# Reordering the first norms and input loads, and merging the sample attention's matmuls over heads, in an eight-core decoder step

### What is the reference?

```python
def layer(x):                                   # d_model 1024, d_ff 2816
    h = rmsnorm(x, norm_ffn1);  x = x + 0.5 * (silu(h @ wg1) * (h @ wu1)) @ wd1
    z = rmsnorm(x, norm_mix) @ w_in             # q 8x64 | k 2x64 | v 2x64 | u 512 | gv 512
    q, k = rope(q), rope(k)
    a = window_attention(q, k, v, sinks)        # window 128, 8 heads on 2 kv heads
    g = gelu(u) * (tril(w_s) @ rmsnorm(gelu(gv)) + b_s)      # chunks of 128
    x = x + concat(rmsnorm(a), rmsnorm(g)) @ w_out
    h = rmsnorm(x, norm_ffn2);  return x + 0.5 * (silu(h @ wg2) * (h @ wu2)) @ wd2
# sample rows: the same layer, but each of the 128 sequences (4 positions) attends to
# its own 128 cached keys and values (2 kv heads) plus its own new ones; outputs are the
# normed rows, the rolled key/value windows and the gv rows.
```

### What does the change do?

In the start: the mask load is split, so that the identity alone goes first and the four masks go behind the x tiles; the first weight chunk is issued once ScalarE's first instruction is done; x tiles 6 to 11 are issued only when weight chunk 1 has landed; VectorE takes each mean before the gain of the tile ahead; the dummy matmuls go from 512 to 128 columns and the 20 ahead of the first transposes go. The norm steps of the first slot's tiles run one unit nearer to their transposes, and the first units' order is changed. In the sample attention one matmul takes two heads (scores) or four heads (values) that share a cached key or value.

```diff
             if s == 0 and h == 0:
-                order[0:12] = [(c, si) for si in range(2) for c in range(3)] + [(0, 2), (1, 2), (2, 2), (0, 3), (1, 3), (2, 3)]
+                order[0:12] = [(c, si) for si in range(2) for c in range(3)] + [(0, 2), (1, 2), (0, 3), (2, 2), (1, 3), (2, 3)]
...
             if s == 0 and j >= GT:
-                at[s, j] = j - 3
+                at[s, j] = (3, 4, 5, 6, 7, 7)[j - GT]
...
+def preps_due(u, ahead):
+    return [(s, j) for (s, j), at in PREP_AT.items() if at - ahead + (s == 0) == u]
...  (sums: preps(u + 3) becomes preps_due(u, 3); means, powers, scalings alike)
             for b in range(8 * part, 8 * part + 8):
-                for h in range(8):
-                    par, hq = h % 2, h // 2
-                    e.matmul(ps[:, 6 + par, hq * 64 + b:hq * 64 + 64:16], lhsT=kTc[par * 64:par * 64 + 64, b, h // 4, :],
-                             rhs=qT[par * 64:par * 64 + 64, hq, b:64:16], start=True, stop=True, skip_group_check=True)
+                for g in range(2):
+                    for par in range(2):
+                        s4 = ps[:, 6 + par, 0:256].rearrange("p (h q) -> p h q", h=4)
+                        e.matmul(s4[:, 2 * g:2 * g + 2, b:64:16], lhsT=kTc[par * 64:par * 64 + 64, b, g, :],
+                                 rhs=qT[par * 64:par * 64 + 64, 2 * g:2 * g + 2, b:64:16], start=True, stop=True,
+                                 skip_group_check=True)
...
-                for h in range(8):
-                    i = e.matmul(ps[0:65, 4, h * 64 + b:h * 64 + 64:16], lhsT=vaugc[:, b, h // 4, :],
-                                 rhs=PT[:, h % 2, (h // 2) * 64 + b:(h // 2) * 64 + 64:16], start=False,
-                                 stop=(b == 15 and h == 7), skip_group_check=True)
+                for g in range(2):
+                    o5 = ps[0:65, 4, :].rearrange("p (h u q) -> p u h q", h=4, u=2)
+                    p5 = PT[:, 0:2, 0:256].rearrange("p u (h q) -> p u h q", h=4)
+                    i = e.matmul(o5[:, :, 2 * g:2 * g + 2, b:64:16], lhsT=vaugc[:, b, g, :],
+                                 rhs=p5[:, :, 2 * g:2 * g + 2, b:64:16], start=False,
+                                 stop=(b == 15 and g == 1), skip_group_check=True)
...  TensorE
-                e.matmul(bank(7), lhsT=identb, rhs=masks[:, 1:5, :], start=True, stop=True)
+                e.matmul(ps[:, 7, 0:128], lhsT=identb, rhs=identb, start=True, stop=True)
...
-        keep_busy(20)
         for j in range(3):
             norm_transpose(0, j)
-            keep_busy((18, 3, 6)[j])
+            keep_busy((20, 14, 14)[j])
...  ScalarE
-        e.dma_start(out=masks[:, :, :], in_=masks_d.rearrange("p (m q) -> p m q", m=5)).then_inc(S["d_c0"], 16)
+        e.dma_start(out=identb, in_=masks_d[:, 512:640]).then_inc(S["d_c0"], 16)
...
-        e.activation(out=stat[:, 31:32], in_=mhalf[:, :], func=AF.Square)
-        for j in range(GT):
+        e.activation(out=stat[:, 31:32], in_=mhalf[:, :], func=AF.Square).then_inc(S["a_table"], 1)
+        for j in range(4):
             prep_sum(0, j)
-            if j == 4:
-                prep_scale(0, 3)
-        prep_scale(0, 4)
+        prep_scale(0, 3)
+        prep_sum(0, 4)
         for u in range(NU + TAIL):
+            if u < NU and UNITS[u][0] == "gu":
+                gate_tanh(*UNITS[u][1:])
+            if u == 0:
+                prep_sum(0, 5)
+                prep_scale(0, 4)
             if u == 1:
                 prep_scale(0, 5)
-            if u < NU and UNITS[u][0] == "gu":
-                gate_tanh(*UNITS[u][1:])
...  VectorE
         prep_mean(0, 0)
         prep_scale(0, 0)
+        prep_mean(0, 1)
         e.wait_ge(S["d_c0"], 32)
         prep_gain(0, 0)
-        prep_mean(0, 1)
         prep_scale(0, 1)
+        prep_mean(0, 2)
         prep_gain(0, 1)
-        prep_mean(0, 2)
         prep_scale(0, 2)
+        prep_mean(0, 3)
         prep_gain(0, 2)
-        for j in range(3, GT):
-            prep_mean(0, j)
+        prep_mean(0, 4)
         for u in range(NU + TAIL):
             if u == 1:
+                prep_mean(0, 5)
                 prep_gain(0, 3)
...  GpSimd
+        e.wait_ge(S["a_table"], 1)
         load_gu(0)
         prep_rsqrt(0, 0)
         load_gu(1)
...  SyncE
         for gt in range(2 * GT):
+            if gt == GT:
+                e.wait_ge(S["d_gu1"], 16)
             load_x(gt)
```

More of the change, by code:

```diff
@@ L226, in make_squares @@
             no["fin", FIN_AT[u - 1]] = len(no)
-        for s, j in preps(u + 3):
+        for s, j in preps_due(u, 3):
             no["prep", s, j] = len(no)
@@ L244 @@
     "d_keep0 d_keep1 d_keep2 d_okv d_okv2 d_og d_oc v_half v_setup a_esink pe_bs a_bsamp pe_ws v_wsamp v_ones v_ckb a_vaugc pe_ktc a_ktc "
-    "a_sq v_msp p_rp v_xsp pe_nt v_hT v_msf p_rf v_fin "
+    "a_table a_sq v_msp p_rp v_xsp pe_nt v_hT v_msf p_rf v_fin "
     "pe_g pe_u a_th v_gs v_hid pe_dn v_dres "
@@ L918, in setup @@
             if u == SETUP_C:
-                e.wait_ge(S["d_c1"], 144)
+                e.wait_ge(S["d_c1"], 160)
                 e.activation(out=esink[:, :], in_=esink[:, :], func=AF.Exp).then_inc(S["a_esink"], 1)
@@ L1303, in dve_program @@
                 fin_scale(*FIN_AT[u - 3])
-            for s, j in preps(u + 2):
+            for s, j in preps_due(u, 2):
                 prep_mean(s, j)
-            for s, j in preps(u + 1):
+            for s, j in preps_due(u, 1):
                 prep_scale(s, j)
@@ L1369, in mask @@
             mi = 1 if blk else (2 if gt == 1 else 0)
+            if gt == 1 and blk == 0:
+                e.wait_ge(S["d_c1"], 160)
             for par in range(2):
@@ L1524, in sp_program @@
         for gt in range(2 * GT):
+            if gt == GT:
+                e.wait_ge(S["d_gu1"], 16)
             load_x(gt)
-        for dst, src in ((gvg[:, :], gvg_d[:, :]), (esink[:, :], sinks_d[:, :]), (wsraw, wsT_d[:, :]), (trilT, trilT_d[:, :]),
+        for dst, src in ((masks[:, 0:4, :], masks_d[:, 0:512].rearrange("p (m q) -> p m q", m=4)), (gvg[:, :], gvg_d[:, :]), (esink[:, :], sinks_d[:, :]), (wsraw, wsT_d[:, :]), (trilT, trilT_d[:, :]),
                          (bsT[:, :], bsT_d[:, :]), (ws4r[:, :], ws4_d[:, :]), (tril4[:, :], tril4_d[:, :]),
```

### What did one profiled run look like?

The page is one execution under the profiler, slowest core; times in us unless marked ns, Lnnn a source line. Parts: engine busy times, 40 slices in busy tenths (PEclk is TensorE's granted clock), DMA queues, the critical chain, the costliest instruction groups (busy, mean ns, idle before and its releaser), DMA issues.

```text
span 1261.5 us, 24341 instructions; the slowest of 8 cores (1255.1 to 1261.5 us)
## 1 busy us (share of the span) xinstructions
PE 1224.6 (97%) x8268; PEld 706.0 (56%) x8268; DVE 688.7 (55%) x1290; ACT 371.7 (29%) x748; POOL 274.7 (22%) x395
## 2 busy tenths in 40 slices
PE   5899999999999999999999999999999999999997
PEld 2556544666545555665565466555555556565663
DVE  2744433444444456667556566785665665743444
ACT  3311200111202233444144344434433433220112
POOL 1111000100111223333133233332323221311012
PEclk9999999999999999999999999999999999999999
DMA  9166725555478923243889346459412364384462
GB/s 242 42 142 136 145 52 132 116 128 137 97 124 222 233 76 66 71 114 52 212 185 196 81 82 138 76 109 233 125 51 42 77 153 81 66 213 113 102 110 100
DMA packets 50590, 153.76 MB, mean 122 GB/s; under 512 B 6216, under 2 KB 9672, under 8 KB 50312
## 3 DMA queue, kind: packets, MB, share of 16 engines
q0 software_dynamic: 29664, 92.29, 39.8%
q1 hardware_dynamic: 17928, 58.57, 13.2%
q10 hardware_dynamic: 2880, 1.36, 0.4%
HBM read 190.92 MB, written 34.61 MB: 179 GB/s over the span
## 4 chain that ended last, share of the span: by engine, by line
PE 93%; DMA 2%; DVE 2%; issue 2%; ACT 0%; DVEq 0%; POOL 0%; ACTq 0%; POOLq 0%
PE ps L428 49%; PE ps L459 24%; PE ps L482 8%; PE ps L636 4%; PE ps L415 1%; DMA gus<-keep 1%; PE ps L534 1%; PE ps L439 1%; DMA gfms<-gfm 1%; PE ps L643 1%; PE ps L476 1%; PE ps L622 1%; PE ps L546 1%; DMA gus<-wgu 1%; PE ps L520 0%
## 5 line engine op out<-in xcount | busy, mean ns | idle before, releaser
L428 PE MATMUL ps<-hT,gus 128*128 128x384 bf16 (+1 forms) x3520 | 559.1, 316 | 7.8 <-DVE th L1015 3.1
L428 PEld LDWEIGHTS ps<-hT,gus 128*128 128x128 bf16 x3520 | 341.4, 98 | 203.0 <-issue 13.5
L763 ACT ACTIVATE th<-ps 128x384 f32<-128x384 f32 (+1 forms) x264 | 125.0, 473 | 533.7 <-PE ps L428 532.4
L1015 DVE SCALAR_TENSOR_TENSOR th<-th,ps 128x384 f32<-128x384 f32 (+1 forms) x264 | 139.9, 530 | 245.4 <-ACT th L763 245.0
L459 PE MATMUL ps<-wds,hid 128*128 128x512 bf16 x1188 | 267.1, 379 | 1.1 <-DVE xres L1044 1.1
L459 PEld LDWEIGHTS ps<-wds,hid 128*128 128x128 bf16 x1188 | 114.2, 98 | 132.4 <-issue 2.9
L1356 POOL TENSOR_TENSOR stat<-stat,mhalf 128x1 f32<-128x1 f32 x121 | 82.2, 681 | 441.3 <-DVE stat L971 426.6
L1044 DVE SCALAR_TENSOR_TENSOR xres<-ps,xres 128x512 f32<-128x512 f32 x132 | 91.1, 690 | 140.9 <-PE ps L459 140.8
L1024 DVE TENSOR_TENSOR hid<-ps,th 128x384 bf16<-128x384 f32 (+1 forms) x220 | 116.7, 531 | 31.7 <-PE ps L428 19.7
L428 PE MATMUL ps<-wreg,gus 128*128 128x384 bf16 x704 | 118.2, 326 | 3.3 <-DVE wreg L992 3.3
L482 PE MATMUL ps<-wreg,hTm 128*128 128x512 bf16 (+1 forms) x552 | 115.2, 351 | 0.0
(11 more groups left out here) (118 smaller groups left out, 794.5 us busy)
## 6 DMA issues: line engine op xcount, KB each, us to landing
gus<-wgu POOLq DMA_DIRECT2D x70, 512.0 KB, 6.5
wds<-wd POOLq DMA_DIRECT2D x60, 384.0 KB, 7.1
gus<-keep POOLq DMA_DIRECT2D x40, 512.0 KB, 4.6
keep<-gus SPq DMA_DIRECT2D x29, 512.0 KB, 5.1
xres<-xin SPq DMA_DIRECT2D x18, 512.0 KB, 13.7
yout<-xres SPq DMA_DIRECT2D x17, 512.0 KB, 3.1
aside<-xres SPq DMA_DIRECT2D x12, 512.0 KB, 6.5
xres<-aside SPq DMA_DIRECT2D x12, 512.0 KB, 10.8
```

Source lines behind the costliest of these rows:

```text
L428: i = e.matmul(ps[:, b, 0:w], lhsT=gus[q % 3][:, half + kc * 128: half + (kc + 1) * 128], rhs=hT_cols(st, st + w)[:, kc, :], start=(kc == ...
L763: e.activation(out=th[n % 2][:, 0:w], in_=ps[:, RING_NO["g", n] % 3, 0:w], func=AF.Tanh, scale=0.5).then_inc(S["a_th"], 1)
L1015: e.scalar_tensor_tensor(out=t, in0=t, scalar=1.0, in1=ps[:, RING_NO["g", n] % 3, 0:w], op0=ALU.add, op1=ALU.mult).then_inc(S["v_gs"], 1)
```

### What were the times without the change?

| | before |
|---|---|
| time, median of 3 | 1262.55 us (1261.33 to 1263.23) |
| profiled execution, its own time | 1263.02 us |
| span of its slowest core | 1261.5 us (cores 1255.1 to 1261.5) |
| TensorE busy (matmul) | 1224.6 us, 97% |
| VectorE / ScalarE / GpSimd busy | 688.7 / 371.7 / 274.7 us |
| share of TensorE in the chain that ended last | 93% |
| mean DMA traffic | 122 GB/s |

### What was predicted before the run?

The prediction took TensorE, with 93% of the chain that ended last, to bound the kernel. From 1262.55 us it took 5.7 for the start and 4.0 for the sample attention: 1252.8 us, between 1248.5 and 1257.0.

### Did it help?

Faster: a run takes 0.91% less time than it did.

| | before | after |
|---|---|---|
| time, median of 4 runs | 1262.62 us | 1251.20 us (1249.38 to 1252.02) |
| ratio | | 0.9909, 95% interval 0.9893 to 0.9925 |
| profiled execution / span of its slowest core | 1263.02 / 1261.5 us (core 1) | 1251.61 / 1250.1 us (core 2) |

The change takes off 11.4 us. The page of the profile after: the span, busy time by engine, and the chain that ended last.

The account below looks back on a forecast made before the run.

Parts of the forecast that it names:

- The sample attention: Sample attention, all on the chain: half the score matmuls save about 0.9 us, a quarter of the value matmuls 3.1, together 4.0.
- The first unit: Start: the first gate/up unit begins near 20.5 us instead of 27.60, 7 us earlier, as the third x tile goes straight on.
- What is taken back: Start: 1.5 us allowed against the first unit's 7 us lead, which leaves about 5.7 us.
- weight chunk 2 landing late: Start: chunk 2, issued near 17 us and taking 11.2 us to land, may hold the third unit a little.
- TensorE being slow in its first units: Start: lighter dummy matmuls may leave TensorE slow in its first units; inside the 1.5 us allowed.
- The way to a slower kernel: Start: held-back x tiles 6 to 11 stall ScalarE's sums and units over 10 us; with low clock about 1266 us; slower 0.02.

### Why was the prediction right, and where its steps missed?

The time, 1251.2 us, lies in the range of 1248.5 to 1257.0, 1.6 us under the 1252.8 that were forecast. That it came so near is partly luck: the first unit came earlier than forecast by a road that the forecast left out, and about half of that surplus was lost again at waits that it did not name. Its own sums are slightly off as well: a first unit at 20.5 instead of 27.6 us, less 1.5, gives 5.6 and not 5.7 us for the start. In what follows, a unit is 16 matmuls of one weight chunk over some 384 tokens (three x tiles).

**The main cause.** The kernel is bound by TensorE, and it got shorter by 11.4 us because TensorE starts useful work earlier and has fewer small matmuls to issue. With the new, shorter dummy matmuls alone, the kernel before took 1256.5 us, 5.9 us less. With the sample attention put back to one matmul per head, the changed kernel took 1255.2 us, 4.0 us more. The two make 9.9 of the 11.4 us and leave 1.5 us for the order of loads, norm steps and units together; that share is a remainder, as the gains of the start don't add (below).

**The sample attention: right, in size and by its mechanism.** The prediction took 4.0 us: 0.9 from half as many score matmuls and 3.1 from a quarter as many value matmuls. The chain shows 1.88 us of scores become 1.04 and 4.38 us of values 1.18, that is 0.84 and 3.20 us. It had taken both value blocks of the kernel before at 2.25 us, where the second took 2.13; three quarters of the two are 3.3, and the prediction does not say why it took 3.1. With the merging taken back, the stretch from the first score to the last value matmul is 17.85 us again instead of 13.8. A value matmul took 33 to 35 ns with 4 columns (2.13 and 2.25 us for 64) and 33 to 41 ns with 16 (0.53 and 0.65 us for 16): here the cost goes by the count, not the columns.

**The first unit: right direction, one step wrong.** The prediction kept the third x tile's sum of squares at 14.7 us and let the first unit follow it at 20.5. The sum moved: it starts at 9.6 to 11.2 us on the eight cores, where it started at 13.4 to 15.1, and the first unit at 17.55 us on the median core. The missed term is the order of loads. With all loads of the start put back as before, the sum was at 13.2 to 15.1 us again and the first unit at 20.65, close to the 20.5 that was forecast without them. Once the tile is early, the limit is another one too: the chain of transposes, gain and scaling from tile to tile on VectorE, 8.1 us on the slowest core from the first transposes (10.57) to the first unit (18.66).

**What is taken back: the places named were wrong, the size half.** The prediction allowed 1.5 us, for weight chunk 2 landing late and for TensorE being slow in its first units. In the changed kernel no unit waited for chunk 2, and the first unit ran at full clock on every core (2.76 us). What took back 2.95 us from the first unit to the sample attention on the median core came in two parts. Some 1.85 us were gone by the first unit over x tiles 6 to 8: the second unit waited for chunk 1 (0.97 us on core 0) or for VectorE's product, and the transposes of x tiles 4 and 5 waited for x tile 5 (1.15 us on core 0, 3.1 on the slowest core). The other 1.1 us went where two tiles' norm steps lie in one unit (0.41 and 2.32 us where 1.67 was waited). The slow clock came behind such waits, not ahead of them: behind the wait for x tile 5, the third and fourth unit together took 7.41 us on one of the eight cores and 6.91 on another, instead of 5.36. The fear of a slow first unit had some ground all the same: with the new dummies alone in the kernel before, it took 3.56 to 4.54 us. The first unit gained 2.9 us more than forecast and 1.45 more were taken back, so the start was worth 7.0 us instead of 5.7.

The gains don't add. The new dummies alone were worth 5.9 us on the kernel before, but putting the old ones back into the changed kernel cost 3.3 us (two runs); putting VectorE's means back behind the gains cost nothing, although the first unit came 2.3 us later; putting the loads back cost 5.5 us on the slowest core, 3.0 on the mean core. Behind the first unit stands the arrival of x tile 5, and a lead that only makes TensorE wait there longer is lost.

**The way to a slower kernel did not come.** The prediction's rival had x tiles 6 to 11, held until chunk 1 has landed, stall the units by over 10 us. Without that hold the kernel took 1250.9 us, with it 1251.2: the hold is neutral.

**The clock.** In the changed kernel TensorE's first eight transposes take 1.01 us and later ones 0.61, and its first twenty dummies 2.34 us where fourteen later ones take 0.94. The Trainium skill, "TensorE: Matmul & The Clock Gate", Part 1, says that the throttled state is the default and activity lifts it; by these durations the trace agrees, though the granted clock of that stretch, 1.00 in the profile's rows, does not show it. A stretch at the lower level, 1.2 instead of 2.4 GHz, costs some 1.7 us here: four units take 12.24 us on core 0 after a wait of 2.32 us, with a granted clock of 0.72 from 49 to 55 us, and 10.56 on the same core where the means were put back and the clock held at 1.00 after the same wait. In the two profiled executions such stretches cost 1.5 us of the mean core before and after the change alike, so the clock is no part of the gain; of the slowest core, which sets the time, they cost 1.7 us before and 5.1 after.

### What carries over to other kernels?

Fillers that keep an engine busy must not stand in its queue ahead of the real work that starts the chain: here 20 dummies stood ahead of the first transposes, and moving and shortening the dummies was worth 5.9 us alone. The same question stands open in the changed kernel, where TensorE waits 1.1 to 3.1 us at transposes that the unit behind them does not need. Before counting a lead at the first instruction, look for the next arrival behind it; only the part that passes that point reaches the end. Where several small matmuls share their weights, count instructions: merging them gave the forecast time almost to the tenth of a microsecond.

### What did the runs show of the hardware that was not expected?

A late load costs more than its wait where the clock falls behind it, in the middle of a kernel as at its start. With the old order of loads put back the third segment started 1.2 us later and the mean core ended 3.0 us later, with a mean granted clock of 0.9950 instead of 0.9971. On the slowest core of the profiled execution TensorE waited 3.18 us from 613.7 us on for an x tile that was fetched again, the clock stood at 0.50 from 616 to 622 us, and the core lost another 3.4 us. That late loads at the start alone cost clock is not shown: the kernel before has the same loads, and lost 1.5 us of the mean core, as the changed kernel did. Nor does every such wait cost clock: behind 0.41 and 2.32 us at the same place core 0 lost 1.7 us in the changed kernel and nothing with the means put back.

The score matmuls, on alternate halves of 64 rows, come 14.7 ns apart before the change (0.94 us for 64) and 16 ns after (0.52 us for 32), so each half takes one every 29 to 33 ns. The value matmuls on all 128 rows come 33 to 41 ns apart.
